# Stick-breaking attention run by pairs of heads in a stream of twelve units

**Profile.** The page is one execution under the profiler, slowest core; times in us unless marked ns, Lnnn a source line. Parts: engine busy times, 40 slices in busy tenths (PEclk is TensorE's granted clock), DMA queues, the critical chain, the costliest instruction groups (busy, mean ns, idle before and its releaser), DMA issues.

```text
span 1671.4 us, 17881 instructions
## 1 busy us (share of the span) xinstructions
PE 1601.0 (96%) x7262; PEld 1244.1 (74%) x7262; DVE 715.5 (43%) x1183; ACT 633.6 (38%) x1160; POOL 139.1 (8%) x74
## 2 busy tenths in 40 slices
PE   6999989988899999999999999889999999999998
PEld 5877768644447888888888887767667888888886
DVE  4344432334434355432323335487754543344343
ACT  6433321354454335422122225544463532232232
POOL 0101111000002020101010101010000010100100
PEclk9999997999999999999999999999999999999999
DMA  5231221100002332322231322131111322323221
GB/s 200 94 113 64 89 97 54 38 26 25 13 13 89 101 132 95 126 88 92 72 125 64 122 85 78 46 125 50 39 39 51 111 92 76 102 88 101 82 82 51
DMA packets 38225, 135.01 MB, mean 81 GB/s; under 512 B 4848, under 2 KB 5232, under 8 KB 37888
## 3 DMA queue, kind: packets, MB, share of 16 engines
q1 hardware_dynamic: 38144, 133.88, 24.2%
HBM read 131.76 MB, written 2.10 MB: 80 GB/s over the span
## 4 chain that ended last, share of the span: by engine, by line
PE 91%; DVE 5%; ACT 3%; issue 1%; DMA 0%; DVEq 0%; SPq 0%; ACTq 0%
PE bank L1125 14%; PE bank L1126 14%; PE bank L1127 14%; PE bank L1176 9%; PE bank L1175 9%; PE bank L1174 9%; PE bank L1338 3%; PE bank L1357 2%; PE bank L1409 1%; PE bank L1144 1%; PE bank L1145 1%; PE bank L1146 1%; PE bank L1348 1%; PE bank L1396 1%; PE bank L1427 1%; PE bank L1279 1%
## 5 line engine op out<-in xcount | busy, mean ns | idle before, releaser
L1125 PE MATMUL bank<-h_hi,w_hi 128*128 128x512 f32 x912 | 367.9, 403 | 0.0
L1126 PE MATMUL bank<-h_hi,w_lo 128*128 128x512 f32 x912 | 364.3, 399 | 0.0
L1127 PE MATMUL bank<-h_lo,w_hi 128*128 128x512 f32 x912 | 363.7, 399 | 0.0
L1437 ACT ACTIVATE w_hi<-w_raw 128x1024 fp32r<-128x1024 f32 (+2 forms) x227 | 229.9, 1034 | 294.6 <-PE bank L1176 204.5
L1865 DVE TENSOR_TENSOR w_lo<-w_raw,w_hi 128x1024 fp32r<-128x1024 f32 (+1 forms) x182 | 227.5, 1261 | 227.9 <-ACT w_hi L1437 227.8
L2344 POOL TENSOR_TENSOR w_lo<-w_raw,w_hi 128x1024 fp32r<-128x1024 f32 (+2 forms) x45 | 107.8, 2395 | 1233.6 <-ACT w_hi L1437 1233.6
L1125 PEld LDWEIGHTS bank<-h_hi,w_hi 128*128 128x128 f32 x912 | 174.1, 191 | 45.0 <-issue 2.9
L1127 PEld LDWEIGHTS bank<-h_lo,w_hi 128*128 128x128 f32 x912 | 173.7, 190 | 42.3
L1126 PEld LDWEIGHTS bank<-h_hi,w_lo 128*128 128x128 f32 x912 | 174.0, 191 | 40.9 <-issue 0.2
L1176 PE MATMUL bank<-w_lo,f_hi 128*128 128x512 f32 x432 | 170.5, 395 | 0.0
L1175 PE MATMUL bank<-w_hi,f_lo 128*128 128x512 f32 x432 | 169.5, 392 | 0.0
(11 more groups left out here) (248 smaller groups left out, 2075.9 us busy)
## 6 DMA issues: line engine op xcount, KB each, us to landing
w_raw<-in_wstream SPq DMA_DIRECT2D x224, 512.0 KB, 3.3
x<-in_x SPq DMA_DIRECT2D x4, 512.0 KB, 6.9
w_k<-in_w_k SPq DMA_DIRECT2D x1, 2048.0 KB, 8.2
w_v<-in_w_v SPq DMA_DIRECT2D x1, 2048.0 KB, 8.8
x<-in_x SPq DMA_DIRECT2D x1, 2048.0 KB, 8.3
w_raw<-in_wstream SPq DMA_DIRECT2D x8, 256.0 KB, 3.0
out<-acc SPq DMA_DIRECT2D x8, 256.0 KB, 2.0
w_raw<-in_wstream SPq DMA_DIRECT2D x2, 444.0 KB, 4.3
```

The source lines that it names most:

```text
L1125: self.nc.tensor.matmul(o, hi[:, j, cols], in_hi[:, j, :], start=(j == 0), stop=False)
L1126: self.nc.tensor.matmul(o, lo[:, j, cols], in_hi[:, j, :], start=False, stop=False)
L1127: done = self.nc.tensor.matmul(o, hi[:, j, cols], in_lo[:, j, :], start=False, stop=(j == nk - 1))
L1437: return self.nc.scalar.activation(out, in_, function, **how)
```

**Old kernel.**

- median of 3 runs: 1670.85 us (1667.19 to 1672.58)
- profiled execution, its own time: 1673.61 us
- profiled execution, its span: 1671.4 us, mean granted TensorE clock 0.975 of full speed
- TensorE matmuls busy: 1601.0 us (96% of the span)
- VectorE busy: 715.5 us (43%)
- ScalarE busy: 633.6 us (38%)
- GpSimd busy: 139.1 us (8%)
- share of TensorE in the chain that ended last: 91%
- stick-breaking stage, first scores to first matmul of the output projection: 1117.0 to 1260.4 us

**Task.**

```python
def _stick_breaking(q, k, v):
    ...
        z = jnp.einsum("bhqd,bhkd->bhqk", qb, kb).astype(jnp.float32) * scale
        ...
        mask = s_idx < t_idx
        log_beta = jax.nn.log_sigmoid(z)
        log_1m = jnp.where(mask, log_beta - z, 0.0)
        suffix = lax.cumsum(log_1m, axis=3, reverse=True) - log_1m
        a = jnp.where(mask, jnp.exp(log_beta + suffix), 0.0)
        outs.append(jnp.einsum("bhqk,bhkd->bhqd", a.astype(v.dtype), vb))
...
def _layer(x, g_attn, w_in, w_conv_a, w_conv_b, b_conv_b, ln_b_g, ln_b_b, w_out,
           g_ffn, w_ff1, w_ff2):
    h = _rmsnorm(x, g_attn)
    p = h @ w_in
    ...
    y_a = a_b * _causal_dwconv(a_c * a_h, w_conv_a)
    g = b_glu[..., :CONV_B_WIDTH] * jax.nn.sigmoid(b_glu[..., CONV_B_WIDTH:])
    g = _causal_dwconv(g, w_conv_b) + b_conv_b
    y_b = jax.nn.silu(_layernorm(g, ln_b_g, ln_b_b))
    o = _stick_breaking(heads(q), heads(k), heads(v))
    y_c = o.transpose(0, 2, 1, 3).reshape(bsz, t_len, SB_WIDTH)
    x = x + jnp.concatenate([y_a, y_b, y_c], axis=-1) @ w_out
    h2 = _rmsnorm(x, g_ffn)
    x = x + jnp.square(jax.nn.relu(h2 @ w_ff1)) @ w_ff2
    return x
```

**Modification.** Two heads (even and odd, e = 0 and 1) are worked on together. A unit is now one of the three units of a head, of both heads of a pair: twelve units in one stream. In the step of unit u, TensorE first makes the scores of unit u+1 of both heads, block by block with the two heads in turn, then the sums of u of head 0 and of head 1, then the values of unit u-1, again with the heads in turn. The softplus runs one unit ahead instead of one head. The scores and softplus of unit 0 stand behind the first two query-key tiles, in front of two more; the tiles of the other heads' queries and keys are put into the stream. The probabilities have two slots by unit, q and k two slots by pair instead of three. `FILL2_STEPS` has ten entries instead of eleven, at earlier steps; there are still 48 steps. The small tiles of statistics and constants are placed in another order in memory.

```diff
-FILL2_STEPS = (0, 3, 6, 9, 12, 15, 20, 24, 30, 36, 37)
+
+FILL2_STEPS = (1, 3, 5, 7, 9, 11, 14, 18, 22, 26)
...
+SB_COUNT = len(SB_UNITS) * SBH // 2
+SB_ROOM = sum(sorted(SB_UNIT_WIDTH)[-2:])
+SB_AT = [u % 2 * (SB_ROOM - SB_UNIT_WIDTH[u % len(SB_UNITS)]) for u in range(SB_COUNT)]
+
+
+def sb_ops(u, e):
+
+    return sum(SP_OPS[w // 2 % len(SB_UNITS)] for w in range(2 * u + e + 1))
+
+
+def sb_probs(k, u, e):
+    return k.at[:, e, SB_AT[u]:SB_AT[u] + SB_UNIT_WIDTH[u % len(SB_UNITS)]]
...
-    def softplus(self, h):
-        for n in range(len(SB_UNITS)):
-            self.sb_scores(h, n)
-            yield
-            self.sb_logs(h, n)
-            yield
-
-    def stick(self, h):
-        for n in range(len(SB_UNITS)):
-            self.sb_sums(h, n)
-            yield
-            if n:
-                self.sb_values(h, n - 1)
-                yield
-        self.sb_values(h, len(SB_UNITS) - 1)
-        if h % 2:
-            self.sb_out(h)
-            self.cats_made.append(4 + h // 2)
+    def stick(self, u):
+
+        if u + 1 < SB_COUNT:
+            self.sb_scores(u + 1)
         yield
+        self.sb_sums(u, 0)
+        yield
+        if u + 1 < SB_COUNT:
+            self.sb_logs(u + 1)
+        self.sb_sums(u, 1)
+        yield
+        if u:
+            self.stick_end(u - 1)
+        yield
+
+    def stick_end(self, u):
+        self.sb_values(u)
+        if u % len(SB_UNITS) == len(SB_UNITS) - 1:
+            pair = u // len(SB_UNITS)
+            self.sb_out(pair)
+            self.cats_made.append(4 + pair)
...
-        for _ in range(4):
+        for _ in range(2):
             next(tiles_qk)
             for _ in range(3):
                 next(on_vector, None)
+        self.two_linear_banks()
+        self.sb_scores(0)
+        self.sb_logs(0)
+        for _ in range(2):
+            next(tiles_qk)
+            for _ in range(3):
+                next(on_vector, None)
 
         def rest():
-            for _ in range(2):
-                yield next(tiles_qk)
             yield from self.by_column("ac ah 2", self.ac_out, 2)
             yield from self.by_column("ac ah 2", self.ah_out, 2)
-            for _ in range(2):
+            for _ in range(4):
                 yield next(tiles_qk)
             for f in range(2):
                 for j in range(KA):
...
 
         self.one_linear_bank()
         fills2 = rest()
-        finish(self.softplus(0))
         unsplit = list(range(KD))
         free_at = None
 
...
                 yield
 
         step = 0
-        for h in range(SBH):
-            ahead = self.softplus(h + 1) if h + 1 < SBH else iter(())
-            for _ in self.stick(h):
-                next(ahead, None)
+        for u in range(SB_COUNT):
+            for _ in self.stick(u):
                 if step in FILL2_STEPS:
                     if next(fills2, "done") == "done":
                         free_at = self.t
...
                     if next(on_vector, "done") == "done" and step % 2:
                         next(norm, None)
                         break
-            finish(ahead)
+        self.stick_end(SB_COUNT - 1)
         finish(fills2, on_vector, norm)
...
+    def two_linear_banks(self):
+        self.rings["linear"] = [[0, 1], -1]
+        self.rings["z"] = [[2, 3, 4, 5, 6, 7], -1]
+
     def one_linear_bank(self):
 
         self.rings["linear"] = [[0], -1]
-        self.rings["z"] = [[2, 3, 4, 5, 6, 7], -1]
         self.y_free, self.ends[1] = self.ends[1], []
...
-    def sb_scores(self, h, n):
-        k = self.k
-        f, r = h // 2, DH * (h % 2)
-        bank = self.take("z", ("z", h, n), ("a_made", 3 * h + n + 1))
-        self.wait_ge("lin_act", self.by_act("qk2_out", 2 * f + 1))
+    def sb_scores(self, u):
+
+        k = self.k
+        pair, n = divmod(u, len(SB_UNITS))
+        banks = [self.take("z", ("z", u, e), ("a_made", 2 * u + e + 1)) for e in range(2)]
+        self.wait_ge("lin_act", self.by_act("qk2_out", 2 * pair + 1))
         for c, (j, at) in enumerate(SB_UNITS[n]):
-            m = self.nc.tensor.matmul(bank[:, at:at + SB_WIDTHS[j]], k.k2[r:r + DH, f % 3, P * j:P * j + P],
-                                      k.q2[r:r + DH, f % 3, P * j:S], start=(c == 0), stop=False, skip_group_check=True)
-        m.then_inc(k.sem["z_raw"], 1)
-
-    def sb_sums(self, h, n):
-        k = self.k
-        bank = k.banks[k.core_bank["z", h, n]]
-        self.wait_ge("sp_dve", SP_HEAD * h + SP_BEFORE[n] + SP_OPS[n])
+            for e in range(2):
+                r = DH * e
+                m = self.nc.tensor.matmul(banks[e][:, at:at + SB_WIDTHS[j]], k.k2[r:r + DH, pair % 2, P * j:P * j + P],
+                                          k.q2[r:r + DH, pair % 2, P * j:S], start=(c == 0), stop=False,
+                                          skip_group_check=True)
+                if c == len(SB_UNITS[n]) - 1:
+                    m.then_inc(k.sem["z_raw"], 1)
+
+    def sb_sums(self, u, e):
+        k = self.k
+        bank = k.banks[k.core_bank["z", u, e]]
+        self.wait_ge("sp_dve", sb_ops(u, e))
         self.wait_ge("consts_r", 1)
-        for j, c0 in SB_UNITS[n]:
+        for j, c0 in SB_UNITS[u % len(SB_UNITS)]:
             for i in range(j, TT):
                 c = c0 + P * (i - j)
                 for src in (k.sp_hi, k.sp_lo):
                     self.nc.tensor.matmul(bank[:, c:c0 + SB_WIDTHS[j]], (k.upper_r if i == j else k.ones_r)[:, :],
-                                          src[:, h % 2, SB_START[i]:SB_START[i] + SB_WIDTHS[i]], start=False,
+                                          src[:, e, SB_START[i]:SB_START[i] + SB_WIDTHS[i]], start=False,
                                           stop=False, skip_group_check=True)
             m = self.nc.tensor.matmul(bank[:, c0:c0 + P], k.ident_r[:, :], k.block_r[:, :], start=False, stop=True,
                                       skip_group_check=True)
         m.then_inc(k.sem["cum_done"], 1)
 
-    def sb_values(self, h, n):
-        k = self.k
-        r = DH * (h % 2)
-        if n == 0 and h % 2 == 0:
+    def sb_values(self, u):
+
+        k = self.k
+        pair, n = divmod(u, len(SB_UNITS))
+        if n == 0:
             for name, value in self.y_free:
                 self.wait_ge(name, value)
-            if h:
-                self.wait_ge("cat_o", h // 2)
+            if pair:
+                self.wait_ge("cat_o", pair)
         self.wait_ge("lin_act", self.by_act("v2_out", 0, TT - 1))
-        self.wait_ge("a_made", 3 * h + n + 1)
-        for j, _ in SB_UNITS[n]:
-            m = self.nc.tensor.matmul(k.banks[1][r:r + DH, P * j:S], k.v2[:, j, DH * h:DH * h + DH],
-                                      k.at[:, SB_START[j]:SB_START[j] + SB_WIDTHS[j]],
-                                      start=(n == 0 and j == SB_UNITS[0][0][0]), stop=(j == 0), skip_group_check=True)
-        m.then_inc(k.sem["vals"], 1)
+        self.wait_ge("a_made", 2 * u + 2)
+        for j, at in SB_UNITS[n]:
+            for e in range(2):
+                r, h = DH * e, 2 * pair + e
+                m = self.nc.tensor.matmul(k.banks[1][r:r + DH, P * j:S], k.v2[:, j, DH * h:DH * h + DH],
+                                          sb_probs(k, u, e)[:, at:at + SB_WIDTHS[j]],
+                                          start=(n == 0 and j == SB_UNITS[0][0][0]), stop=(j == 0), skip_group_check=True)
+                if j == SB_UNITS[n][-1][0]:
+                    m.then_inc(k.sem["vals"], 1)
...
-        slot = f // 2 % 3
-        if f >= 6:
-
-            self.wait_ge("z_raw", 3 * 2 * (f // 2 - 2))
+        slot = f // 2 % 2
+        if f >= 4:
+
+            self.wait_ge("z_raw", 2 * len(SB_UNITS) * (f // 2 - 1))
```

More of the change, by code:

```diff
@@ L212 @@
 SP_OPS = [5, 4, 4]
-SP_BEFORE = [0, 5, 9]
-SP_HEAD = 13
 class Kernel:
@@ L238, in place_all @@
         place = self.place
-        top = (self.nc.sbuf_usable_end - 16 * 1024) // 64 * 64
+        top = (self.nc.sbuf_usable_end - 16 * 1024) // 128 * 128
         base = self.nc.sbuf_base
@@ L242, in place_all @@
         self.vec = place("vec", self.end, [NVEC])
-        at = self.end
+        self.stat = place("stat", self.end, [2, 5, TT])
         self.ident_r, self.upper_r, self.ones_r, self.block_r = (
-            place(n, at + 512 * i, [P], F32R) for i, n in enumerate(("ident_r", "upper_r", "ones_r", "block_r")))
+            place(n, self.end, [P], F32R) for n in ("ident_r", "upper_r", "ones_r", "block_r"))
         self.w_raw = place("w_raw", self.end, [NRAW, CH])
@@ L248, in place_all @@
         self.w_lo = place("w_lo", self.end, [NW, CH], F32R)
-        self.stat = place("stat", self.end, [2, 5, TT])
         self.junk = place("junk", self.end, [512])
@@ L320, in place_all @@
         self.cat = place("cat", at, [KD, S])
-        self.q2 = place("q2", self.end, [3, S])
-        self.k2 = place("k2", self.end, [3, S])
+        self.q2 = place("q2", self.end, [2, S])
+        self.k2 = place("k2", self.end, [2, S])
         self.v2 = place("v2", self.end, [TT, 512])
```

(58 more changed lines are left out.)

**Predicted.** TensorE was taken to bound the kernel, also in the stick-breaking stage. Terms of -10 (scores), -7 (values), -4 (opening), +3 (units without filling tiles) and +2 us (late splits) gave -16 us: 1655 us, range 1645 to 1665.

**Effect.** Faster: a run takes 1.8% less time than it did.

The kernel after takes 1641.89 us (median of 4 runs, 1639.94 to 1642.71) beside 1671.71 us of the kernel before in the same job: ratio 0.9823, 95% interval 0.98 to 0.9846. That is 30 us faster, where 16 us were forecast.

What follows compares the result with a forecast made beforehand.

Steps and rivals of the forecast that it cites:

- all that the change does lies in the stage: Whole kernel: every term of the sum, -16 us together, concerned the stick-breaking attention stage; none stood for moved buffers.
- The overlap of neighbouring heads: Attention scores and values: even and odd head's matmuls, set adjacent, overlap on different array halves; -10 us scores, -7 us values.
- The opening: Start of the stage: TensorE's 4.76 us idle for the first softplus goes, less about 1 us copy wait; -4 us.
- The late splits: End of the stage: all eight splits of the concatenated heads fall behind the last unit; about 2 us more idle.
- The tail without filling tiles: Some five of twelve units have no filling tile, ScalarE needing about as long as TensorE; 2 to 4 us back, +3 summed.
- The forecast's slower case: Stage: neither overlap appears and units starve for softplus while late splits hold TensorE; about 1677 us, chance of slower 0.04.

**Why the prediction was right in direction and wrong in size.**

The forecast was 16 us faster, all of it from the rewritten attention stage; the kernel got 30 us faster. The main cause of the measured outcome is one that the forecast did not price: the new places of the buffers in memory. The kernel before with nothing changed but these places took 1649.5 us instead of 1670.7, 21 us less; the kernel after with the old places took 1659.4 us instead of 1641.9, 17.5 us more. The rewritten stream accounts for the rest, 8 to 11 us, where 16 were forecast. So the direction was right, but two misses lie behind the size: a large gain that had no term, and a stage that gave about half of its sum.

**The step that failed first: "all that the change does lies in the stage".** The change also puts the small statistics tile ahead of the constants. By the code this moves the split weights by 192 bytes, from 64 bytes past a multiple of 128 onto one, counted from the first buffer. (It also rounds the start of the upper region of buffers to 128 bytes; no run has this alone.) The full diff showed it, and no term of the sum stood for it. It makes the 512-column matmuls of the linear layers start every 0.227 us instead of 0.234, and these are TensorE's main work in the whole kernel: 2736 of them times 0.007 us are 19 us. The cleanest number is the stretch from the output projection to the end, at full clock and with almost no idle time: 404.5 us with the old places and 397.9 us with the new ones, under the old stream as under the new. Ahead of the stage the kernel after was 13.1 us shorter, with as much time at the lower clock there as the kernel before (71.4 us in both traces). The Trainium skill's page "SBUF — State Buffer", section "Operand start alignment", asks only for starts at multiples of the element size and says that this is about legality, not speed. All places here obey that, and the runs show that speed still hangs on them.

**Which rule the places follow stays open.** With only the split weights moved 64 bytes up (and the activations behind them by 128), the kernel took 1654.4 us, and the stretch to the end 405.7 us, even slower than with the old places. But the loss lay mostly in other matmuls: those that stream the weights went from 390 to 398 ns, while those that hold them stayed at 394 to 396 ns, near the 392 to 396 ns of the kernel after and not at the 399 to 403 ns of the kernel before. In both slow cases the weights start 64 bytes past a multiple of 128 and h on one, so these remainders alone do not say which matmuls slow down. That the places of both operands count together is a guess: the old and the new places differ in the weights and not in h, but also in the constants and the raw weights, and the third placement moved both operands.

**The overlap of neighbouring heads: right as a mechanism, mis-sized as a gain.** Forecast: neighbours on different halves of the array overlap, worth 17 us. The trace has it, on the row halves and on the column halves: two 512-column scores in 1.06 us where one took 1.05, two 512-column values in 1.01 us where one took 1.00. The Trainium skill's page "TensorEngine Tiling (Array Packing)", section "Key Properties", says that different tiles can load weights and multiply in parallel; the trace agrees. With the convolution's normalisation held back, the mean clock in the stage is 0.98 with the heads together and apart, and there the overlap cut TensorE's busy time in the stage from 148.9 to 134.3 us: 14.6 us, close to the 17. But the stage shortened by 6.6 us only (154.0 to 147.5), since TensorE's idle time rose from 5.1 to 13.2 us. The step that failed here is the size of what comes back: against the 17 us the forecast set 3 us of waiting, and the runs showed 8 us.

In the kernel as it was changed, the overlap was worth still less: with the heads pulled apart (and the odd head's values a unit later) it took 1642.5 us, beside 1641.9. In the stage that is 1.7 us (156.3 to 154.6). TensorE's idle time rose from 8.8 to 17.2 us: 5.2 us of this are waits for the softplus in the tail, 1.6 us a longer wait for the convolution. And the granted clock was at the lower of its two levels, 1.2 GHz, for 17.0 us of the stage instead of 6.8, with TensorE busy for 13.6 and 2.8 us of these; at half clock that is, as an estimate, 5 us more, about the difference between 1.7 and 6.6 us. The other two runs with this stream, which only place buffers otherwise, also show a mean clock of 0.94 and 0.95 in the stage. The clock was low when TensorE went on after its longest wait: a plain float32 matmul of 512 columns then had a record of 1.06 us, beside 0.59 us for the same line 14 us later at 2.4 GHz.

**The wait that the forecast lacked: 7.4 us for the convolution.** As soon as the last tap of the second convolution is handed to VectorE, TensorE's next step is the sum over its result. VectorE had been busy with taps and softplus without a break for 14 us at that point. This wait came with the new order and not with the overlap: it is 5.8 us with the heads apart. Holding the normalisation back by a few steps took it away and shortened the stage by 7.1 us (kernel: 1636.8 us), 4.0 us of idle time and 3.1 us of busy time.

**The opening: right.** Forecast 4 us less: the 4.76 us of idle time before the first sums went, and 0.8 us of waiting for the second query-key tile's copy came. The kernel before also ran at the lower clock for 6.8 us there, from 1123.2 us on in its trace; that went too, and had no term. This belongs to the 6.3 us that the stage gained by the order without the overlap (162.6 us with the old order and the new places, 156.3 us with the new order and the heads apart).

**The late splits: right.** Forecast 2 us more. TensorE stood 2.0 us before the output projection, since the list of filling tiles never reported its end and all eight splits fell behind the last unit.

**The tail without filling tiles: right as a wait, too small.** Forecast 3 us back. Waits for the softplus behind the opening are 5.4 us after, all in the tail, and 1.1 us before. With them came 10.2 us at the lower clock in the tail (3.4 us before), for which the sum had no term; with the heads apart there were none. The forecast's slower case, 1677 us, stands beside no sum; both overlaps appeared, so its condition was not met.

The stage's account by trace: 165.9 us before; 3.3 us less by the places, 6.3 us less by the order, 1.7 us less by the overlap: 154.6 us. The last two are 8 us where the sum had 16. Each is taken from one trace, and taken in another order the shares shift: under the new stream the places are worth 2.0 us of the stage (156.6 to 154.6).

**What to carry to other kernels.**

A diff that moves buffers is a change to every matmul that reads them: price it first, by the start-to-start time of the commonest matmul in a stretch that the change does not touch, and time the new places alone. A gain on the engine that bounds a stage is worth only what its neighbours are ahead: before counting an overlap, look for the next step that waits for an engine that is already busy without a break, move that step, and read the granted clock on both sides. Pull the halves of a mechanism apart on the chip even where the trace shows it at work; that it works does not say that it pays.

**What the runs showed of the hardware.**

- The places of buffers in SBUF alone changed the start-to-start time of a 512-column matmul with a weight load each from 0.234 to 0.227 us (3%), with the same lengths of the weight loads (191 and 190 ns). A third placement slowed other matmuls, those that stream the weights (records of 398 ns beside 390). The rule behind it was not found.
- Matmuls on different column halves (128 rows by 64 columns) that write the two halves of one bank overlap as fully as those on different row halves: 1.01 us for two of 512 columns, 1.00 us for one.
- Time that TensorE saves and then waits can be lost twice in this kernel: 17.2 us of idle time in a stretch of 154.6 us came with a granted clock of 0.94, 8.8 us in 156.3 us with 0.98. How the waits lie counts too: 13.2 us in 147.5 us also came with 0.98.
